# Interleaving the chunk attention of phase 3 with the feed-forward loop of the tile before it

## The chip, the cores and the metric

The kernel runs on the 8 cores of one Trainium2 chip. The batch has 4 sequences of 8192 tokens. Each sequence is given to two cores; one of them works on it in reversed token order, so that each core produces the output of 4096 tokens. The cores do not talk to each other. The metric is the device time of the slowest core in microseconds (us). The engines of a core, by the names of the profile, are PE (TensorE, matrix products), PEld (its weight loads), DVE (VectorE), ACT (ScalarE), POOL (GpSimd) and SP (SyncE, which here only issues transfers).

## The reference, cut to what matters

```python
# mod vectors sh1, sc1, g1, ... come from c
h = h + 0.5 * (1.0 + g1) * _swiglu(_ada_norm(h, norm_ffn1, sh1, sc1), wg1, wu1, wd1)
u = _ada_norm(h, norm_mix, sh2, sc2)
h = h + (1.0 + g2) * _token_mix(u, ...)          # [y_ssd, y_attn] @ w_out
h = h + 0.5 * (1.0 + g3) * _swiglu(_ada_norm(h, norm_ffn2, sh3, sc3), wg2, wu2, wd2)

def _ada_norm(h, gain, shift, scale): return _rms(h) * gain * (1.0 + scale) + shift
def _swiglu(u, wg, wu, wd): return (silu(u @ wg) * (u @ wu)) @ wd      # 1024 -> 2816 -> 1024
```

`_token_mix` joins a bidirectional state-space scan (SSD, chunks of 128 tokens, 8 heads) with windowed attention (128 tokens to each side, 8 query heads on 2 key heads, one sink logit per head) and multiplies the 1024 joined channels by `w_out`.

## The kernel before, in words

**Three phases.** Activations lie as channels on partitions, tokens along the free axis. Phase 1 takes the 16 tiles of 512 tokens through the first feed-forward (FFN) and stores the residual of the own half as X1 and the normed input U2. Phase 2 projects U2, does the convolution, and makes per chunk of 128 tokens what phase 3 needs: CTS, EBD, SBS, YP, SZ, QTS, KTS, VES in DRAM. Phase 3 (from line 699), which the change is about, walks the 8 tiles of 512 tokens of the own half from the last to the first.

**One tile of phase 3 before.** `load_chunk` (line 730) issues the eight loads of a chunk into one of two slots (NB = 2). For each of the four chunks of the tile (lines 747 to 792): two matmuls multiply CTS by the running backward state `hbb` (this will be called the state product); DVE turns it into `yg` and POOL updates the state `hb`; ACT takes the sum of squares (Square), then a square root (Sqrt) and DVE scales the SSD half of `ymix`; then, for each of two key heads, three score blocks are made on PE in three PSUM banks 1 to 3 and exponentiated (Exp) on ACT into PT, and 12 small matmuls multiply PT by the values (the PV product, 65 columns, the last being the denominator); DVE divides into the attention half of `ymix`; eight transposes and one copy on ACT put the chunk into `ymT`. After four chunks, 64 matmuls with `wout` follow (lines 793 to 798), then `norm_tile` (Square of the whole tile on ACT, 8 matmuls with ones, Sqrt, a reciprocal and 16 multiplies on DVE into `u3`), then `ffn_tile`: `ffn_up` (line 366) with 11 steps of 32 matmuls, each step on one pair of gate and up weights (wgb, wub; two slots), Silu on ACT and a product on DVE for each half step; and `ffn_down` (line 386) with 8 steps of 22 matmuls (wdb, two slots) and one DVE add each (line 217 is the helper that records it). Line 801 stores the tile (outT) through POOL.

**What sets the order.** Python calls append operations to one list; `Prog.op` (line 38) finds what each reads and writes, and `finish` (line 76) gives every engine its operations in list order with semaphore waits. An engine never passes a waiting instruction. So where an operation stands in the list is its place in its engine's queue. All loads go through SP, all stores through POOL. Before, the operations of a tile stand one stage after the other: chunks, `wout`, norm, FFN. `ffn_up` and `ffn_down` take a table of hooks, functions called after step s (or before the first, key -1); phase 1 uses them, phase 3 did not.

```python
            xt = xts[tix % 2]; xk = ("x", tix % 2)
            dma(xt, X1v[:, :, ti * 512:(ti + 1) * 512], (), [xk], ("xl3", tix % 2))
            norm_tile(xt, xk, u3, "u3", sq, rstd, 2, sgb)
            ffn_tile(1, xt, xk, u3, "u3", hT, 2, rings)
            dma(outv[:, :, ti * 512:(ti + 1) * 512], xt, [xk], [("out", ti)], ("os", tix % 2))
```

The tile buffer `xt` is one of two, taken in turn: it is loaded, changed in place by the `wout` and down adds, and stored.

Of the kernel before, what the change touches and what calls it, by code (L numbers as in the profile page):

```python
# [155 lines left out]
def build(S, debug=False):  # L156
# [26 lines left out]
    with es:  # L183
# [557 lines left out]
        load_chunk(0)  # L741
        n = 0
        for tix in range(NT3):
            ti = NT3 - 1 - tix
            xt = xts[tix % 2]; xk = ("x", tix % 2)
            dma(xt, X1v[:, :, ti * 512:(ti + 1) * 512], (), [xk], ("xl3", tix % 2))
            for cq in range(4):
                c = order[n]; s = n % NB
                assert c // 4 == ti
                ci = c % 4  # L750
                if n + 1 < len(order): load_chunk(n + 1)
                n += 1
                for g in range(2):
                    mm(ps[0][:, g * 256:(g + 1) * 256], ctl[s][:, g, :], hbb[:, g * 256:(g + 1) * 256], True, True,
                       [("ctl", s), "hbb"], [PSK(0)])
                tt("dve", yt1.rearrange("p (h d) -> p h d", d=64), ps[0][:, 0:512].rearrange("p (h d) -> p h d", d=64),
                   bc(ebl[s][:, 0:8], 2, 64), ALU.mult, [PSK(0), ("ebl", s)], ["yt1"])
# [7 lines left out]
                act(junk, yg, AF.Square, ["yg", "gss"], ["junk", "gss"], accum=gss[:, 0:1])  # L765
                ts("dve", gss[:, 1:2], gss[:, 0:1], 1.0 / 512, EPS, ALU.mult, ALU.add, ["gss"], ["gss1"])
                act(gss[:, 1:2], gss[:, 1:2], AF.Sqrt, ["gss1"], ["gss1"])
                recip(gss[:, 2:3], gss[:, 1:2], ["gss1"], ["gss2"])
                stt("dve", ymix[:, 0:512], yg, gss[:, 2:3], sm[:, O_SNW:O_SNW + 512], ALU.mult, ALU.mult, ["yg", "gss2", "sm"], ["ymix_s"])
                for kvh in range(2):  # L770
                    for blk in range(3):
                        bA = 1 + blk
# [2 lines left out]
                        if blk != 1:
                            mm(ps[bA][:, 0:512], ident_bf, NEGp if blk == 0 else NEGn, False, True, CONSTS, [PSK(bA)])
                        act(PT[blk], ps[bA][:, 0:512], AF.Exp, [PSK(bA)], [("PT", blk)])
                    bV = 4 + kvh
                    for r in range(4):
                        for blk in range(3):  # L780
                            mm(ps[bV][:, r * 65:(r + 1) * 65], PT[blk][:, r * 128:(r + 1) * 128], vel[s][:, blk, kvh * 65:(kvh + 1) * 65],
                               blk == 0, blk == 2, [("PT", blk), ("vel", s)], [PSK(bV)])
# [4 lines left out]
                    tt("dve", ymix[:, 512 + kvh * 256:512 + (kvh + 1) * 256].rearrange("p (r d) -> p r d", d=64), pv3[:, :, 0:64],
                       bc(den[:, kvh * 4:(kvh + 1) * 4], 2, 64), ALU.mult, [PSK(bV), ("den", kvh)], [("ymix_a", kvh)])
                for cc in range(8):
                    tr(psb[6][:, cc * 128:(cc + 1) * 128], ymix[:, cc * 128:(cc + 1) * 128], ident_bf,  # L790
                       ["ymix_s", ("ymix_a", 0), ("ymix_a", 1), "ident"], [PSK(6)])
                cp("act", ymT[:, :, ci * 128:(ci + 1) * 128], psb[6][:, 0:1024].rearrange("p (a b) -> p a b", b=128), [PSK(6)], [("ymT", ci)])
            for m in range(8):
                b = 4 + (m % 2)
                for cc in range(KC):
                    mm(ps[b][:, 0:512], wout[:, cc, m * 128:(m + 1) * 128], ymT[:, cc, :], cc == 0, cc == KC - 1,
                       ["wout"] + [("ymT", i) for i in range(4)], [PSK(b)])
                stt("dve", xt[:, m, :], ps[b][:, 0:512], Gm[:, 8 + m:8 + m + 1], xt[:, m, :], ALU.mult, ALU.add, [PSK(b), "Gm", xk], [xk])
            norm_tile(xt, xk, u3, "u3", sq, rstd, 2, sgb)
            ffn_tile(1, xt, xk, u3, "u3", hT, 2, rings)  # L800
# [82 lines left out]
```

How the kernel before makes its waits and increments, by code:

```python
        def run(e, lst, fin=False):  # L104
            for o in lst:
                for (sem, c) in o.waits: e.wait_ge(sem, c)
                ins = o.fn(e)
                if o.dma: ins.then_inc(o.sem, 16)
                elif o.signal: ins.then_inc(o.sem, 1)
            if fin:
                for (sem, c) in finals: e.wait_ge(sem, c)
```

## Time and profile before

| | us |
|---|---|
| runs of the kernel before, median of 2 | 6062.85 (5961.28 and 6164.43) |
| the profiled execution, its own time | 5825.31 |
| its span (first to last instruction, slowest core) | 5823.8 |
| spans of its 8 cores | 5791.1 to 5823.8 |
| tile stores of phase 3, first and last issue | 4216.2 and 5814.6 (7 periods of 228.3) |

The page gives the busy time of each engine, the span in 40 slices and the chain of work that ended last. Its shares are means over three phases of different kinds, so the change is read from the stretch of phase 3 alone. "Idle before" is time in which an engine had nothing running before an instruction, and the arrow names what ended it. PEclk is the share of its full clock of 2.4 GHz that PE was granted: 1.00, or 0.50 (1.2 GHz), or a mean of the two.

### The profile page before, as it was taken

To read this page: it belongs to the slowest core of one execution; us is meant where nothing else is said; L and a number is where in the kernel's file an instruction comes from. 1 tells how busy PE (TensorE), PEld (TensorE's weight loads), DVE (VectorE), ACT (ScalarE), POOL (GpSimd) and SP (SyncE) were. 2 spreads that over 40 slices of the span, in tenths; PEclk is the share of its full clock that TensorE was granted. 3 is DMA by queue.
4 is the path that set the end of the run, shared out by engine and by line. 5 is a ranking of instruction groups with operands and counts; after the bars stand their busy time and mean duration, and the time that the engine had idled before them with its cause. 6 is when DMAs were issued, how large, how long until landed. Compare 5 with 4: busy or idle time off the path is not lost.

```text
span 5823.8 us, 64955 instructions; the slowest of 8 cores (5791.1 to 5823.8 us)
## 1 busy us (share of the span) xinstructions
PE 4372.9 (75%) x22578; PEld 2237.1 (38%) x22578; DVE 1888.8 (32%) x3420; ACT 1492.0 (26%) x2330; POOL 305.1 (5%) x396
## 2 busy tenths in 40 slices
PE   8839399999999999846555555554867858758778
PEld 8814144444444444324433333332323323323323
DVE  0013133433434334321145455443232232232222
ACT  0012022221222221122344444444132132221221
POOL 0010000000000000000011111111000000000000
PEclk9999699999999999978877777775977968869779
DMA  8888755555544545320011111103424324234233
GB/s 197 157 148 184 146 185 174 175 194 176 188 162 164 182 154 178 112 57 23 23 34 36 37 38 39 33 30 92 139 75 141 98 95 147 93 100 153 84 111 120
DMA packets 335422, 680.77 MB, mean 117 GB/s; under 512 B 84480, under 2 KB 176640, under 8 KB 335104
## 3 DMA queue, kind: packets, MB, share of 16 engines
q1 hardware_dynamic: 216624, 555.01, 30.0%
q0 software_dynamic: 118480, 121.61, 10.1%
q8 instruction: 189, 3.10, 0.2%
q14 instruction: 129, 1.06, 0.1%
HBM read 637.91 MB, written 114.71 MB: 129 GB/s over the span
## 4 chain that ended last, share of the span: by engine, by line
PE 59%; DMA 15%; DVE 11%; ACT 7%; issue 6%; POOL 0%; SPq 0%; DVEq 0%; ACTq 0%; POOLq 0%
PE ps L195 58%; DVE warena L208 8%; DMA wgb<-wg 4%; DMA wub<-wu 4%; DMA warena<-wgb 3%; ACT warena L205 3%; ACT warena L221 3%; DMA wdb<-wd 2%; ACT L205 1%; DVE warena L214 1%; PE ps L198 1%; DMA warena<-wdb 1%; DVE warena L229 1%; DVE warena L226 0%; SPq L236 0%
## 5 line engine op out<-in xcount | busy, mean ns | idle before, releaser
L195 PE MATMUL ps<-warena 128*128 128x512 bf16 (+5 forms) x18664 | 3812.6, 364 | 917.1 <-ACT warena L205 316.4
L195 PEld LDWEIGHTS ps<-warena 128*128 128x128 bf16 x18664 | 1804.4, 102 | 2874.9 <-issue 1264.2
L208 DVE TENSOR_TENSOR warena<-ps,warena 128x512 bf16<-128x512 f32 (+2 forms) x656 | 433.9, 663 | 1541.5 <-PE ps L195 1470.2
L205 ACT ACTIVATE warena<-ps 128x512 f32<-128x512 f32 (+1 forms) x880 | 508.8, 597 | 1570.5 <-PE ps L195 1560.9
L208 DVE TENSOR_TENSOR warena<-warena 128x512 f32<-128x512 f32 (+5 forms) x968 | 586.0, 625 | 363.2 <-ACT warena L221 329.6
L205 ACT ACTIVATE warena<-warena 128x2 f32<-128x2 f32 (+6 forms) x279 | 224.7, 816 | 972.7 <-DVE warena L217 566.7
L205 ACT ACT_TABLE_LOAD x245 | 314.3, 1283 | 469.3 <-DVE warena L214 257.4
L217 DVE SCALAR_TENSOR_TENSOR warena<-ps,carena,warena 128x512 f32<-128x512 f32 x256 | 192.3, 751 | 708.0 <-PE ps L195 708.0
L221 ACT ACTIVATE warena<-ps 128x260 bf16<-128x260 f32 (+7 forms) x519 | 267.8, 529 | 522.5 <-PE ps L195 330.2
L195 PE MATMUL ps<-carena,warena 128*128 128x1 f32 (+3 forms) x2240 | 326.7, 283 | 94.1 <-ACT warena L205 40.1
L195 PEld LDWEIGHTS ps<-carena,warena 128*128 128x128 f32 (+1 forms) x2240 | 300.7, 220 | 110.1 <-issue 103.7
L198 PE MATMUL ps<-carena,warena 128*64 128x128 bf16 (+1 forms) x962 | 117.6, 281 | 275.8 <-DVE warena L208 253.0
L195 PE MATMUL ps<-warena,carena 128*128 128x512 bf16 (+2 forms) x584 | 138.9, 354 | 153.3 <-ACT warena L205 138.0
L208 DVE TENSOR_TENSOR warena<-ps,carena 128x256 f32<-128x256 f32 (+1 forms) x128 | 34.6, 291 | 663.7 <-PE ps L195 663.7
L198 PEld LDWEIGHTS ps<-carena,warena 128*64 128x64 bf16 (+1 forms) x962 | 86.7, 133 | 310.3 <-issue 309.2
L214 DVE TENSOR_SCALAR warena<-warena,carena 128x512 bf16<-128x512 f32 x320 | 175.2, 547 | 36.5 <-DVE warena L208 3.6
L229 DVE RECIPROCAL warena<-warena 128x4 f32<-128x4 f32 (+2 forms) x136 | 150.4, 1106 | 82.0 <-ACT warena L205 74.7
L205 ACT ACTIVATE warena<-ps,carena 128x256 bf16<-128x256 f32 x224 | 106.3, 474 | 204.7 <-PE ps L195 189.3
L195 PEld LDWEIGHTS ps<-warena,carena 128*128 128x128 bf16 (+1 forms) x584 | 68.1, 118 | 203.1 <-issue 173.4
L221 ACT ACTIVATE carena<-carena 128x512 bf16<-128x512 f32 x33 | 20.6, 624 | 336.3 <-POOL carena L208 335.7
L208 DVE TENSOR_TENSOR warena<-carena,warena 128x512 bf16<-128x512 bf16 (+1 forms) x160 | 101.6, 685 | 0.0
L221 ACT ACTIVATE warena<-warena 128x512 bf16<-128x512 f32 (+1 forms) x97 | 50.5, 521 | 157.3 <-DVE warena L208 157.3
(55 smaller groups left out, 678.6 us busy)
## 6 DMA issues: line engine op xcount, KB each, us to landing
warena<-wgb SPq DMA_DIRECT2D x264, 512.0 KB, 3.9
warena<-wub SPq DMA_DIRECT2D x264, 512.0 KB, 4.6
warena<-wdb SPq DMA_DIRECT2D x192, 704.0 KB, 5.2
warena<-w_ada SPq DMA_DIRECT2D x9, 4096.0 KB, 22.1
warena<-xT SPq DMA_DIRECT2D x16, 2048.0 KB, 13.2
X<-warena POOLq DMA_DIRECT2D x8, 2048.0 KB, 8.3
U<-warena POOLq DMA_DIRECT2D x16, 1024.0 KB, 12.0
warena<-X SPq DMA_DIRECT2D x8, 2048.0 KB, 10.1
```

Of the source, the lines that this page charges most:

```text
L195: P.op("pe", lambda e: e.matmul(out, lhsT, rhs, start=start, stop=stop), r, w)
L198: P.op("pe", lambda e: e.transpose(out, in_, ident_), r, w)
L205: P.op("act", lambda e: e.activation(out=out, in_=in_, func=func, **kw), r, w)
L208: P.op(eng, lambda e: e.tensor_tensor(out=out, in0=in0, in1=in1, op=op), r, w)
L214: P.op(eng, lambda e: e.tensor_scalar(out=out, in0=in0, scalar1=s1, scalar2=s2, op0=op0, op1=op1), r, w)
L217: P.op(eng, lambda e: e.scalar_tensor_tensor(out=out, in0=in0, scalar=scalar, in1=in1, op0=op0, op1=op1), r, w)
L221: P.op("act", lambda e: e.activation(out=out, in_=in_, func=AF.Copy), r, w)
L229: P.op("dve", lambda e: e.reciprocal(out=out, in_=in_), r, w)
```

## The change

The body of one tile is cut into 50 functions: per chunk 12 (`s0` with the chunk loads of the next chunk and the state product up to Square; `s1` with Sqrt; `s1b`; three scores, PV, three scores, PV; `s6` with the transposes) and two for `wout`; a further 7 make the norm. Those of tile t+1 are handed as hooks to the FFN of tile t: five of the 50 after each of the up steps 0 to 9, and one of the norm's after each of the down steps 0 to 6. Only the first tile's are run ahead of its FFN. The PSUM banks 0 to 5 are the FFN's, so the attention has two banks left: BY = 6 for the state product, PV and even `wout` blocks, BA = 7 for all scores, the transposes and odd `wout` blocks. The load of the next tile's `xt` (`p3_loadx`) now stands ahead of the FFN of the current tile. The norm has its own two scratch buffers (ntm3).

```diff
+        BY = 6; BA = 7
-                    for blk in range(3):
-                        bA = 1 + blk
-                        mm(ps[bA][:, 0:512], ktl[s][0:64, blk, kvh * 128:(kvh + 1) * 128], qtl[s][0:64, kvh * 512:(kvh + 1) * 512],
-                           True, blk == 1, [("ktl", s), ("qtl", s)], [PSK(bA)])
...
+            def mk_scores(kvh, blk):
+                def f():
+                    mm(ps[BA][:, 0:512], ktl[s][0:64, blk, kvh * 128:(kvh + 1) * 128], qtl[s][0:64, kvh * 512:(kvh + 1) * 512],
+                       True, blk == 1, [("ktl", s), ("qtl", s)], [PSK(BA)])
+                    if blk != 1:
+                        mm(ps[BA][:, 0:512], ident_bf, NEGp if blk == 0 else NEGn, False, True, [], [PSK(BA)])
+                    act(PT[blk], ps[BA][:, 0:512], AF.Exp, [PSK(BA)], [("PT", blk)])
+                return f
...
+            for kvh in range(2):
+                for blk in range(3): st.append(mk_scores(kvh, blk))
+                st.append(mk_pv(kvh))
...
+        def tile_pre_stages(tix):
...
+            for cq in range(4):
+                st += chunk_stages(tix * 4 + cq)
...
+            st.append(mk_o((0, 1, 2, 3))); st.append(mk_o((4, 5, 6, 7)))
+            st.append(lambda: norm_a(xt, xk, sq, "sq"))
+            st.append(lambda: norm_b(sq, "sq", BY))
+            st.append(lambda: norm_c1(rstd, "rstd", BY))
+            st.append(lambda: norm_c2(rstd, "rstd"))
+            st.append(lambda: norm_c2r(rstd, "rstd"))
+            st.append(lambda: norm_c3(xt, xk, u3, "u3", rstd, "rstd", 2, ntm3, NTK3, (0, 1, 2, 3)))
+            st.append(lambda: norm_c3(xt, xk, u3, "u3", rstd, "rstd", 2, ntm3, NTK3, (4, 5, 6, 7)))
+            return st
...
+        load_chunk(0)
+        p3_loadx(0)
+        for f in tile_pre_stages(0): f()
+        for tix in range(NT3):
...
+            if tix + 1 < NT3:
+                p3_loadx(tix + 1)
+                stg = tile_pre_stages(tix + 1)
+                n_norm = 7
+                pre = stg[:-n_norm]; post = stg[-n_norm:]
+                slots_u = list(range(11)); slots_d = [-1, 0, 1, 2, 3, 4, 5, 6]
+                tgt = [("u", k) for k in slots_u] + [("d", -1)]
+                per = -(-len(pre) // len(tgt))
+                for i, f in enumerate(pre):
+                    kind, k = tgt[i // per]
+                    (hu if kind == "u" else hd).setdefault(k, []).append(f)
+                for i, f in enumerate(post):
+                    hd.setdefault(slots_d[1 + i], []).append(f)
+            ffn_up(1, u3, "u3", hT, rings, hu)
+            ffn_down(1, xt, xk, hT, 2, rings, hd)
             dma(outv[:, :, ti * 512:(ti + 1) * 512], xt, [xk], [("out", ti)], ("os", tix % 2))
```

**How instructions move.** In the rows below, names beginning with d_ are semaphores of single load or store streams, epe, eact, edve and epool those of the engines; "waits" lists what the instruction waits for.

SP, the end of one tile's FFN before (the last down weights, then the next tile's `xt`, X, and its first chunk loads):

```order
L236 DMA warena<-X 128x8x512 [waits d_64]
L236 DMA warena<-CTS 128x256 [waits d_54]
L236 DMA warena<-EBD 128x16 [waits d_55,edve_67,epool_68]
L236 DMA warena<-SBS 128x512 [waits d_56,epool_68]
L236 DMA warena<-YP 128x512 [waits d_57,edve_67]
```

and SP at the same place in the change:

```order
L236 DMA warena<-wdb 128x2816 [waits d_21,epe_65]
L236 DMA warena<-X 128x8x512 [waits edve_67,d_64]
L236 DMA warena<-wgb 128x2048 [waits d_14]
L236 DMA warena<-wub 128x2048 [waits d_15]
L236 DMA warena<-CTS 128x256 [waits d_54]
L236 DMA warena<-EBD 128x16 [waits d_55,epool_68]
```

Before, X waited for a store stream whose last store was two tiles old, and the first up weights stood 32 chunk loads further on; now X waits (edve_67) for the last down add of the tile that is just ending and (d_64) for the store of that tile, since it goes into the same buffer, and the first up weights of the next FFN step stand behind it.

SP in the change around up step 2, the chunk loads of `s0` (before, up weights followed each other here):

```order
L236 DMA warena<-wub 128x2048 [waits d_15,epe_65]
L236 DMA warena<-CTS 128x256 [waits d_45,epe_65]
L236 DMA warena<-EBD 128x16 [waits d_46,edve_67,epool_68]
L236 DMA warena<-SBS 128x512 [waits d_47,epool_68]
L236 DMA warena<-YP 128x512 [waits d_48,edve_67]
L236 DMA warena<-SZ 128x512 [waits d_49,edve_67]
L236 DMA warena<-QTS 64x1024 [waits d_50,epe_65]
L236 DMA warena<-KTS 64x3x256 [waits d_51]
L236 DMA warena<-VES 128x3x130 [waits d_52,epe_65]
L236 DMA warena<-wgb 128x2048 [waits d_16]
```

The weights of step 3 now stand behind VES, which waits (epe_65) for the second PV product of the chunk that used the slot.

PE, the scores and the first PV product of a chunk before:

```order
L195 MATMUL ps<-carena,warena 128x256 [waits d_45,eact_66]
L195 MATMUL ps<-carena,warena 128x256
L195 MATMUL ps<-warena 128x512 [waits d_51,d_50]
L195 MATMUL ps<-carena 128x512
L195 MATMUL ps<-warena 128x512 [waits eact_66]
L195 MATMUL ps<-warena 128x512
L195 MATMUL ps<-carena 128x512
L195 MATMUL ps<-warena 128x65 [waits eact_66,d_52,edve_67]
```

and in the change, from the end of up step 0 to the first PV product:

```order
L195 MATMUL ps<-warena 128x512 x23
L195 MATMUL ps<-carena,warena 128x256 [waits d_45]
L195 MATMUL ps<-carena,warena 128x256
L195 MATMUL ps<-warena 128x512 [waits d_51,d_50]
L195 MATMUL ps<-carena 128x512
L195 MATMUL ps<-warena 128x512 [waits eact_66]
L195 MATMUL ps<-warena 128x512 [waits d_16]
L195 MATMUL ps<-warena 128x512 x7
L195 MATMUL ps<-warena 128x512 [waits d_17,edve_67]
L195 MATMUL ps<-warena 128x512 x15
```

The second score matmul (waits eact_66) now needs the Exp of the first, which shares its bank, and the matmuls of up step 1 (from d_16) stand behind it.

## Rows read from the trace of the kernel before

**Rows 1.** Stretches of one tile: attention, wout, norm, FFN; then one chunk (columns above them).

```profile
core 7: us, PE busy (x) PEld busy (x) DVE busy (x) ACT busy (x) POOL busy (x), PEclk, DMA share, GB/s
4443.32:4512.44 69.12, 32.85 (x175) 13.16 (x176) 23.39 (x53) 33.36 (x52) 11.16 (x9) 0.54 0.38 117
4512.44:4528.47 16.03, 16.03 (x64) 6.66 (x64) 5.26 (x7) 0.00 (x0) 0.00 (x0) 0.87 0.00 0
4528.47:4553.04 24.57, 3.16 (x9) 0.97 (x9) 14.05 (x19) 5.53 (x3) 0.00 (x0) 0.68 0.00 0
4553.04:4672.06 119.02, 116.83 (x528) 51.85 (x529) 20.48 (x29) 14.42 (x23) 0.00 (x0) 0.98 0.46 152
...
4478.45:4495.11 16.66, 8.59 (x47) 3.35 (x46) 5.49 (x13) 8.34 (x13) 1.50 (x1) 0.50 0.28 74
```

**Rows 2.** Waits of PE over seven tiles: total us, times, longest.

```profile
PE ps L195 <- ACT warena L205: 242.4, 112, 9.0
```

**Rows 3.** Timeline of a chunk and the norm: start us, duration us, engine, instruction, idle before.

```profile
4495.11 0.63 PE L195 MATMUL ps<-carena,warena 128*128 128x256 bf16 x2
...
4499.51 1.28 ACT L205 ACT_TABLE_LOAD   x1 [0.34 <-DVE warena L214]
...
4501.03 1.28 ACT L205 ACT_TABLE_LOAD   x1
...
4502.32 1.57 ACT L205 ACTIVATE warena<-ps 128x512 bf16<-128x512 f32 x3
...
4506.73 0.61 PE L195 MATMUL ps<-carena 128*128 128x512 bf16 x1
...
4507.49 0.60 ACT L205 ACTIVATE warena<-ps 128x512 bf16<-128x512 f32 x1 [0.37 <-PE ps L195]
4508.23 0.71 PE L195 MATMUL ps<-warena 128*128 128x65 bf16 x10 [0.75 <-ACT warena L205]
...
4510.16 1.01 PE L198 MATMUL ps<-carena,warena 128*128 128x128 bf16 x8 [1.23 <-DVE warena L208]
...
4539.31 3.35 DVE L229 RECIPROCAL warena<-warena 128x512 f32<-128x512 f32 x1 [2.10 <-ACT warena L205]
```

**Rows 4.** Timeline of SP's issues: last chunk load, first up weights, two steps later on.

```profile
4493.16 0.38 SPq L236 DMA_DIRECT2D warena<-VES  x1
...
4493.64 0.43 SPq L236 DMA_DIRECT2D warena<-wgb  x1
...
4567.61 0.32 SPq L236 DMA_DIRECT2D warena<-wgb  x1
...
4574.52 0.32 SPq L236 DMA_DIRECT2D warena<-wgb  x1
```

**Rows 5.** The view of wgb in phase 3, its last line.

```profile
DMA to landing us min/median/max: 3.1/3.3/6.6
```

**Rows 6.** Timeline of a tile's end: last add, store issue; then the store's landing.

```profile
4443.27 0.75 DVE L217 SCALAR_TENSOR_TENSOR warena<-ps,carena,warena 128x512 f32<-128x512 f32 x1 [4.00 <-PE ps L195]
...
4444.59 0.92 POOL L236 DMA_DIRECT2D outT<-warena  x1 [191.41 <-DVE warena L217]
...
DMA to landing us min/median/max: 7.5/8.5/8.6
```

**Rows 7.** Loads issued between 4661 and 4664 us, median landing; then a stretch with DMA full.

```profile
warena<-X SPq DMA_DIRECT2D x1, 2048.0 KB, 12.5
...
warena<-CTS SPq DMA_DIRECT2D x1, 64.0 KB, 12.2
...
4665.00:4671.00 6.00, 4.82 (x24) 2.00 (x22) 0.75 (x1) 0.00 (x0) 0.00 (x0) 1.00 1.05 389
```

**Rows 8.** Granted clock in stretches of 2 us: after idle, and at the start of wout.

```profile
4448.00:4450.00 2.00, 0.00 (x0) 0.00 (x0) 0.96 (x3) 1.26 (x4) 1.53 (x3) 0.59 1.01 401
...
4514.44:4516.44 2.00, 2.00 (x6) 0.76 (x5) 0.25 (x1) 0.00 (x0) 0.00 (x0) 0.50 0.00 0
4516.44:4518.44 2.00, 2.00 (x10) 0.84 (x9) 0.65 (x2) 0.00 (x0) 0.00 (x0) 0.95 0.00 0
```

More of the change, by code:

```diff
@@ L707, in build @@
         sgb = [WA.alloc([512], F32) for _ in range(2)]
+        ntm3 = [WA.alloc([512], F32) for _ in range(2)]
+        NTK3 = (("ntm3", 0), ("ntm3", 1))
         wgu = [(WA.alloc([KC, 256], BF16), WA.alloc([KC, 256], BF16)) for _ in range(2)]
@@ L739, in load_chunk, with chunk_stages, s0 @@
             dma(vel[s], VES[c:c + 3].rearrange("b p n -> p b n"), (), [("vel", s)], ("l_ve", s))
[L741 to L750, printed above, removed]
+        def chunk_stages(n):
+            c = order[n]; s = n % NB; ci = c % 4
+            st = []
+            def s0():
                 if n + 1 < len(order): load_chunk(n + 1)
-                n += 1
                 for g in range(2):
[L754 to L757, printed above, removed]
+                    mm(ps[BY][:, g * 256:(g + 1) * 256], ctl[s][:, g, :], hbb[:, g * 256:(g + 1) * 256], True, True,
+                       [("ctl", s), "hbb"], [PSK(BY)])
+                tt("dve", yt1.rearrange("p (h d) -> p h d", d=64), ps[BY][:, 0:512].rearrange("p (h d) -> p h d", d=64),
+                   bc(ebl[s][:, 0:8], 2, 64), ALU.mult, [PSK(BY), ("ebl", s)], ["yt1"])
                 tt("dve", yt1, yt1, ypl[s], ALU.add, ["yt1", ("ypl", s)], ["yt1"])
@@ L765, in build, with s1, s1b @@
                 act(junk, yg, AF.Square, ["yg", "gss"], ["junk", "gss"], accum=gss[:, 0:1])
+            st.append(s0)
+            def s1():
                 ts("dve", gss[:, 1:2], gss[:, 0:1], 1.0 / 512, EPS, ALU.mult, ALU.add, ["gss"], ["gss1"])
                 act(gss[:, 1:2], gss[:, 1:2], AF.Sqrt, ["gss1"], ["gss1"])
+            st.append(s1)
+            def s1b():
                 recip(gss[:, 2:3], gss[:, 1:2], ["gss1"], ["gss2"])
-                stt("dve", ymix[:, 0:512], yg, gss[:, 2:3], sm[:, O_SNW:O_SNW + 512], ALU.mult, ALU.mult, ["yg", "gss2", "sm"], ["ymix_s"])
@@ L770, in build @@
-                for kvh in range(2):
-                    for blk in range(3):
-                        bA = 1 + blk
-                        mm(ps[bA][:, 0:512], ktl[s][0:64, blk, kvh * 128:(kvh + 1) * 128], qtl[s][0:64, kvh * 512:(kvh + 1) * 512],
-                           True, blk == 1, [("ktl", s), ("qtl", s)], [PSK(bA)])
[L775 to L778, printed above, removed]
+                stt("dve", ymix[:, 0:512], yg, gss[:, 2:3], sm[:, O_SNW:O_SNW + 512], ALU.mult, ALU.mult, ["yg", "gss2"], ["ymix_s"])
@@ new lines, in chunk_stages @@
+            st.append(s1b)
+            def mk_scores(kvh, blk):
[6 more added lines that the diff above has]
+                return f
@@ L789, in build @@
-                for cc in range(8):
[L790 to L798, printed above, removed]
@@ L799, in build, with s6 @@
[L799 to L800 removed]
+                       bc(den[:, kvh * 4:(kvh + 1) * 4], 2, 64), ALU.mult, [PSK(BY), ("den", kvh)], [("ymix_a", kvh)])
+                return f
+            for kvh in range(2):
+                for blk in range(3): st.append(mk_scores(kvh, blk))
+                st.append(mk_pv(kvh))
+            def s6():
+                for cc in range(8):
+                    tr(psb[BA][:, cc * 128:(cc + 1) * 128], ymix[:, cc * 128:(cc + 1) * 128], ident_bf,
+                       ["ymix_s", ("ymix_a", 0), ("ymix_a", 1)], [PSK(BA)])
+                cp("act", ymT[:, :, ci * 128:(ci + 1) * 128], psb[BA][:, 0:1024].rearrange("p (a b) -> p a b", b=128), [PSK(BA)], [("ymT", ci)])
@@ new lines, in chunk_stages, with p3_x, mk_o, f @@
+            st.append(s6)
+            return st
+        def p3_x(tix): return xts[tix % 2], ("x", tix % 2)
+        def tile_pre_stages(tix):
+            ti = NT3 - 1 - tix
+            xt, xk = p3_x(tix)
+            st = []
+            for cq in range(4):
+                st += chunk_stages(tix * 4 + cq)
+            def mk_o(ms):
+                def f():
+                    for m in ms:
+                        b = BY if m % 2 == 0 else BA
+                        for cc in range(KC):
+                            mm(ps[b][:, 0:512], wout[:, cc, m * 128:(m + 1) * 128], ymT[:, cc, :], cc == 0, cc == KC - 1,
+                               ["wout"] + [("ymT", i) for i in range(4)], [PSK(b)])
+                        stt("dve", xt[:, m, :], ps[b][:, 0:512], Gm[:, 8 + m:8 + m + 1], xt[:, m, :], ALU.mult, ALU.add, [PSK(b), xk], [xk])
+                return f
+            st.append(mk_o((0, 1, 2, 3))); st.append(mk_o((4, 5, 6, 7)))
[6 more added lines that the diff above has]
+            st.append(lambda: norm_c3(xt, xk, u3, "u3", rstd, "rstd", 2, ntm3, NTK3, (4, 5, 6, 7)))
+            return st
```

17 lines of the change are left out of this document (12 added, 5 removed).

## The prediction

> **What bounds the kernel now.** I read the page first, whose 40 slices show PE near full through phase 1 and at 5 to 9 tenths later, then cut one tile of phase 3 into its stages with the view of stretches [rows 1]. The reader is to see that the four stages follow each other: 69.1 us of attention in which PE is busy 32.9 us, at a mean clock of 0.54; 16.0 us of `wout`; 24.6 us of norm with PE busy 3.2; and 119.0 us of FFN with PE busy 116.8 at 0.98. So 69.1 + 16.0 + 24.6 = 109.7 us of a tile's 228.3 are ahead of its FFN, and little of that is matrix work. The view of waits says for whom PE waits in seven tiles: 242.4 us, in 112 waits, for ACT [rows 2]. The timeline of one chunk shows the chain: from the state product (4495.11) through DVE, Square, two table loads and Sqrt to the first Exp at 4502.32 [rows 3]. What bounds phase 3 outside the FFN is this latency, not an engine's load.
>
> Seven of the eight tiles lose the serial stage in the change; the first keeps it. The sum is made against the profiled execution, 5825.3 us. The two runs shown beside it have a median of 6062.85, 4.1% more; the forecast is in the frame of the profile.
>
> **1. The serial stage goes.** 7 tiles x 109.7 us, less the matrix work, which now stands in the FFN's PE queue. At full clock a 512-column matmul of the FFN takes 0.216 us: two up weights are issued 4574.52 - 4567.61 = 6.91 us apart [rows 4], which is 32 matmuls. `wout` has 64 (13.8 us), the norm 8 (1.7). A chunk has PE busy 8.59 us at clock 0.50 [rows 1]; half would be 4.3, but not all of it scales, so I take 4.6, times four is 18.4. Together 33.9 us. Net: -75.8 per tile. The FFN also starts without the ramp that its first matmuls have now, -2.4 (worked out in 4).
>
> **2. Waits of PE inside the slots.** A slot is what is hooked behind one up step: five functions of a tile's 50. PE is in order, so each wait there delays the next up step. Three prices, from rows 3:
> - score to next score, now in one bank: the score at 4506.73 ends at 4507.34, its Exp starts 0.15 later, lasts 0.60, and PE resumes 0.14 after it: 0.89.
> - the same right after a Silu, which needs another table: plus 1.28, so 2.17. PV as the successor covers 0.12 of either with its first two matmuls.
> - transposes after PV: 1.23, and `wout` after the copy that follows them about 1.3 (the same kind of hand-over, with a copy of 1.02).
> From the state product's end to the first Exp the chain is 4502.32 - 4495.74 = 6.6.
> Slot 0 (s0, s1, s1b, two scores): 6.6, plus 0.4 because DVE first finishes the FFN's product, plus 0.74 for the Exp, less 0.43 for the first score: 7.3. Slot 1: 2.05 + 0.89 + 0.89 = 3.8. Slot 2: 1.2. Slot 3: 2.17 + 0.89 + 0.77 = 3.8. Slot 4: 2.17 + 0.77 + 1.23 = 4.2. Slot 5 begins with Sqrt, so two table loads on the path: 4.3 + 0.89 = 5.2. Slot 6: 3.8. Slot 7: nothing waits on PE. Slot 8: ACT is still at slot 7's chain and the Silus behind it: about 0.8 + 4.1 + 0.77 + 0.89 = 6.6. Slot 9: 2.05 + 1.23 + 1.3 = 4.5. Sum 40 us per tile. Bounds: 30 if ACT is further ahead in slots 0, 5 and 8 than I think, 55 if DVE's and POOL's work stretches the chains. The FFN's banks give slack: PE may finish the next step while ACT is behind. ACT's own load, even with some 25 table loads of 1.28 a tile, stays under half of the tile, so it is late, not full.
>
> The Trainium skill speaks against such mixing: "ScalarE: Activation LUTs", section "What ACT_TABLE_LOAD costs", puts a switch of set at 2.66 us, a load of 1.28 and a drain of 1.38. The trace has the same load, but no drain behind it: Exp starts 0.01 us after the load at 4501.03 has ended [rows 3]. By the row a switch is 1.28 and the sum stands; by the skill's figure it would be the third rival below.
>
> **3. Weights late after slots 2 and 4.** `load_chunk` in `s0` now stands between the up weights on SP. Its last load, VES, waits for the second PV product of the chunk that used the slot, and in slots 2 and 4 that product is in the very same slot. The next weights are issued about 0.5 after it (VES 4493.16, wgb 4493.64) [rows 4] and land 3.3 after that [rows 5], some 3.9 to 4.4 after the PV; PE has 2.1 us of work and waits in between. So 2.2 a time, 4.4 per tile. In slot 7 the PV lies one slot back and the up step covers it; in slot 0 nothing is waited for.
>
> **4. The clock.** In attention PE is granted 0.50; with PE idle it falls (0.59 in 4448 to 4450, no matmul there) and it came back only some 4 us into the dense `wout` that began at 4512.44 (0.50 until 4516.4, then 0.95) [rows 8]. A return costs what the dense matmuls lose: 4512.44 to 4516.6 at half is about 2.1; the FFN's start, 119.0 against 114, minus small waits, agrees with 2.4. With waits of 4 to 7 us in slots 0, 5 and 8 the clock surely falls; with 3.8 spread over a 6 us slot it probably does. I take 7 of 10 slots x 2.4 = 17, plus 2 for slot work done at half: 19 per tile. Ends: 5 (slots 0 and 8 alone) and 27 (all ten).
>
> **5. The tile's end.** Now X of the next tile stands ahead of the first up weights on SP, and it waits for the store of the tile that is ending. From the last matmul (T): the norm's 16 multiplies now lie between the down adds on DVE. They are 14.05 less the reciprocal's 3.35 and about 1 for the rest, so 10 us [rows 1, 3], in two halves of 5 against 4.75 per down step, so the last add ends at about T + 3.0, not T + 0.9. The store is issued 0.57 after an add (4444.02 to 4444.59) [rows 6], lands 8.5 later [rows 6]: T + 12.1. Then X and, behind it, the weights. That they come in line is seen where CTS, 64 KB, took 12.2 us just behind X's 12.5 [rows 7]. At 389 GB/s [rows 7] X and one weight load, 2.6 MB, take 6.7, plus about 2 to start: T + 21. PE waits 21 us and pays a return of the clock: 23.4. This is at six ends (tile 0's X goes to the other, fresh buffer; the last tile loads none). Ends: 14 if the weights pass X, 28 if X takes its 12.5. Before, the up weights had landed long before the FFN.
>
> **6. The first tile.** Run ahead alone, its scores share one bank at half clock. Per key head three Exps are no longer behind one another but between the matmuls: about 2.3 more, 8 times: +18.5. The last FFN starts about 2 later for its `u3`: +2.
>
> POOL's own work and the loads of chunks do not reach the path: they are issued a slot or more ahead.
>
> **Sum.** Per tile: -109.7 + 33.9 - 2.4 + 40 + 4.4 + 19 = -14.8; x 7 = -104. Ends: 6 x 23.4 = +140. First and last: +20.5. Total +57: 5825 + 57 = about 5882 us, 1.0% slower.
>
> **The rivals.**
> - Faster: the clock holds through the slots and the waits are at their lower end. Per tile -109.7 + 33.9 - 2.4 + 30 + 2 + 5 = -41, x 7 = -288; ends 6 x 16 = +96; +20: 5653. For it: phase 1 has hooks too and runs near full. Against: its hooks contain no chain of PE, ACT and PE. Chance 0.12.
> - Slower: the clock. PE is granted 0.50 through the whole attention although it is busy half of the time [rows 1]. If a slot's own work runs at half (+18 in place of 2) and every up step begins with a return (24), term 4 is 42 in place of 19: +161, 6043. It decides from 27 per tile on, where 2% is passed. Chance 0.22.
> - A switch of table costs on the path about twice the load, because ACT must first empty when Silus and Exps alternate: 10 switches on the path x 1.28 x 7 = +90: 5972. Against: the row shows 0.01 after a load [rows 3]. Chance 0.05. (By the drain that the Trainium skill gives in "ScalarE: Activation LUTs", "What ACT_TABLE_LOAD costs", it would be 10 x 1.38 x 7 = +97, an estimate from that page.)
> - The weights pass X on the queue, or the store is quicker: 6 x 7 less, 5840. Against: CTS behind X. Chance 0.11.
>
> **How the numbers follow.** The forecast has 0.50, with a range of its own of 5790 to 5980. A measurement of this kernel tells about 2% from no change, which is 5709 and 5942. Forecast: 0.36 within, 0.13 slower, 0.01 faster. First rival 0.12 faster. Second 0.20 slower, 0.02 within. Third 0.04 slower, 0.01 within. Fourth 0.10 within, 0.01 faster. Sums: 0.14, 0.49, 0.37. All lower ends together give about 5650, all upper ones about 6110; 5740 to 6040 leaves out some 2 in 10.
>
> **What would show it.** In the changed trace: PE waits for DMA of the up weights, six times about 21 us, with X issued just before them and after the store's landing; PE waits for ACT some 280 us over seven tiles; 160 to 180 table loads in place of 70; a tile period near 230 us, granted clock in the up loop between 0.7 and 0.9. A period under 210 refutes terms 2 and 4, ends without a gap refute 5.

## The result and the profile after

The changed kernel takes 1.0159 times the kernel before, with a 95% interval from 1.0143 to 1.0176: 1.6% slower. Its executions took 5922 to 5935 us, those of before beside them 5829 to 5848 (the medians over all executions are 6123 and 5842). In a part of the executions of every kernel here the cores of one half of the chip, or of both, show a lower granted clock and the time is longer, so such executions are left out of the times and ratios given here and below, and stretches and timelines are read on cores without it. The profiled execution took 5922.4 us. Core 0 of it is read here, beside the rows of before, which are of core 7.

The page of the slowest core, core 6, shows the two sums in which the change is seen at once: the same matrix work, and 105 more table loads (before: 245).

```profile
span 5920.8 us, 64667 instructions; the slowest of 8 cores (5890.7 to 5920.8 us)
...
PE 4426.4 (75%) x22578; PEld 2252.4 (38%) x22578; DVE 1870.4 (32%) x3420; ACT 1634.0 (28%) x2435; POOL 302.1 (5%) x396
...
L205 ACT ACT_TABLE_LOAD x350 | 449.1, 1283 | 1068.8 <-PE ps L195 707.4
```

Next, one tile in stretches, on core 0 of the change: the wait at the tile's end, the up steps with the five functions behind each, the down steps, and the whole from store to store (columns as in [rows 1]).

```profile
core 0: us, PE busy (x) PEld busy (x) DVE busy (x) ACT busy (x) POOL busy (x), PEclk, DMA share, GB/s
4566.60:4588.22 21.62, 0.00 (x0) 0.03 (x1) 2.56 (x5) 0.00 (x0) 3.22 (x3) 0.55 0.71 264
4588.22:4749.00 160.78, 116.63 (x515) 48.32 (x516) 35.38 (x74) 65.64 (x87) 7.17 (x6) 0.82 0.30 98
4749.00:4808.87 59.87, 56.53 (x262) 25.43 (x260) 25.21 (x35) 7.89 (x6) 0.00 (x0) 0.99 0.22 73
4569.93:4808.87 238.94, 173.16 (x776) 73.78 (x776) 60.59 (x108) 73.54 (x93) 10.39 (x9) 0.84 0.32 108
```

The four stages of [rows 1] are gone; what was serial lies in the up loop. But the tile takes 238.94 us, store to store, against 228.3, and PE is busy 173.16 of them at a mean granted clock of 0.84. The other 65.8 us are waits. The waits of PE from the first FFN to the end answer to [rows 2]:

```profile
PE ps L195 <- ACT warena L205: 233.8, 126, 7.6
PE ps L195 <- DMA warena<-wgb: 158.3, 20, 21.7
PE ps L198 <- DVE warena L208: 28.4, 21, 1.6
```

So the waits for ACT, which hooking was to hide under the FFN, are nearly all still there (242.4 before), and one for DMA is new. What has gone is the wait of PE for the norm's multiplies on DVE ahead of each FFN, in the same view of before:

```profile
PE ps L195 <- DVE warena L214: 116.4, 7, 16.6
```

In the change only the first FFN, whose norm runs ahead of it, still waits so (16.64). The 116.4 us gained there are less than the 158.3 that the weights now cost. The timeline shows where each stands: first the end of a tile, then slots (what is hooked behind one up step), most with the first wait of PE behind an up step (columns as in [rows 3]).

```profile
4562.76 3.83 PE L195 MATMUL ps<-warena 128*128 128x512 bf16 x17
4568.63 0.74 DVE L217 SCALAR_TENSOR_TENSOR warena<-ps,carena,warena 128x512 f32<-128x512 f32 x1
4569.93 0.92 POOL L236 DMA_DIRECT2D outT<-warena  x1 [138.09 <-DVE warena L217]
4577.52 0.37 SPq L236 DMA_DIRECT2D warena<-X  x1
4577.99 0.52 SPq L236 DMA_DIRECT2D warena<-wgb  x1
4578.61 0.37 SPq L236 DMA_DIRECT2D warena<-wub  x1
4588.22 9.26 PE L195 MATMUL ps<-warena 128*128 128x512 bf16 x32 [21.63 <-DMA warena<-wgb]
...
4605.97 9.52 PE L195 MATMUL ps<-warena 64*128 64x512 bf16 x34 [7.63 <-ACT warena L205]
...
4615.89 1.28 ACT L205 ACT_TABLE_LOAD   x1 [1.70 <-PE ps L195]
4617.18 0.60 ACT L205 ACTIVATE warena<-ps 128x512 bf16<-128x512 f32 x1
4617.92 0.78 PE L195 MATMUL ps<-warena 128*128 128x65 bf16 x11 [2.06 <-ACT warena L205]
...
4633.49 0.61 PE L198 MATMUL ps<-carena,warena 128*128 128x128 bf16 x8 [1.52 <-DVE warena L208]
...
4636.62 9.07 PE L195 MATMUL ps<-warena 128*128 128x512 bf16 x33 [2.31 <-DMA warena<-wgb]
...
4648.13 0.37 PE L195 MATMUL ps<-warena 64*128 64x512 bf16 x1 [2.12 <-ACT warena L205]
...
4662.85 0.37 PE L195 MATMUL ps<-warena 64*128 64x512 bf16 x1 [2.17 <-ACT warena L205]
...
4670.08 9.61 PE L195 MATMUL ps<-warena 128*128 128x512 bf16 x33 [2.26 <-DMA warena<-wgb]
...
4683.93 0.37 PE L195 MATMUL ps<-warena 64*128 64x512 bf16 x1 [3.92 <-ACT warena L205]
...
4712.04 0.37 PE L195 MATMUL ps<-warena 64*128 64x512 bf16 x1 [1.05 <-ACT warena L221]
...
4712.57 7.39 PE L195 MATMUL ps<-warena 128*128 128x512 bf16 x33
...
4722.62 0.58 PE L195 MATMUL ps<-warena 64*128 64x512 bf16 x1 [2.66 <-ACT warena L205]
...
4743.65 31.67 PE L195 MATMUL ps<-warena 128*128 128x512 bf16 x140 [1.26 <-ACT warena L221]
```

PE's last matmul ends at 4566.6 (4562.76 + 3.83). The last add starts at 4568.63, the store is issued at 4569.93, X at 4577.52 and the weights just behind it; PE resumes at 4588.22. The transfers issued there have these landing times (median us, last figure):

```profile
outT<-warena POOLq DMA_DIRECT2D x1, 2048.0 KB, 7.5
warena<-X SPq DMA_DIRECT2D x1, 2048.0 KB, 9.1
warena<-wgb SPq DMA_DIRECT2D x1, 512.0 KB, 10.0
warena<-wub SPq DMA_DIRECT2D x1, 512.0 KB, 10.8
```

Before, the store landed after 8.5 us [rows 6], X after 12.5 [rows 7], and wgb after 3.3 [rows 5], three times sooner than behind X.

### The profile page after: what moved, and what is told of

Its sections match the earlier page's. It is cut to its first block, busy times and chain, and to the rows that moved or that the text cites. A ratio compares the mean times of both kernels' runs of the same rounds, so it can differ in the third digit from the quotient of the medians.

```text
span 5920.8 us, 64667 instructions; the slowest of 8 cores (5890.7 to 5920.8 us)
## 1 busy us (share of the span) xinstructions
PE 4426.4 (75%) x22578; PEld 2252.4 (38%) x22578; DVE 1870.4 (32%) x3420; ACT 1634.0 (28%) x2435; POOL 302.1 (5%) x396
## 4 chain that ended last, share of the span: by engine, by line
PE 59%; DMA 17%; DVE 9%; ACT 7%; issue 6%; DVEq 0%; SPq 0%; ACTq 0%; POOL 0%; POOLq 0%
PE ps L195 58%; DVE warena L208 7%; DMA warena<-wgb 5%; DMA wgb<-wg 4%; DMA wub<-wu 4%; ACT warena L221 3%; ACT warena L205 3%; DMA wdb<-wd 2%; ACT L205 2%; DVE warena L214 1%; DMA outT<-warena 1%; PE ps L198 1%; DVE warena L226 0%; DVEq L106 0%; SPq L236 0%
## 5 line engine op out<-in xcount | busy, mean ns | idle before, releaser
L195 PE MATMUL ps<-warena 128*128 128x512 bf16 (+5 forms) x18664 | 3904.5, 369 | 998.1 <-ACT warena L205 359.3
L195 PEld LDWEIGHTS ps<-warena 128*128 128x128 bf16 x18664 | 1831.9, 104 | 3037.8 <-issue 1540.6
L205 ACT ACTIVATE warena<-ps 128x512 f32<-128x512 f32 (+1 forms) x880 | 516.7, 597 | 1350.6 <-PE ps L195 1339.9
L208 DVE TENSOR_TENSOR warena<-warena 128x512 f32<-128x512 f32 (+5 forms) x968 | 573.4, 612 | 364.3 <-ACT warena L221 331.0
L205 ACT ACTIVATE warena<-warena 128x2 f32<-128x2 f32 (+6 forms) x279 | 224.7, 817 | 874.9 <-DVE warena L217 446.9
L221 ACT ACTIVATE warena<-ps 128x260 bf16<-128x260 f32 (+7 forms) x519 | 267.5, 529 | 512.2 <-PE ps L195 332.7
L205 ACT ACTIVATE warena<-ps,carena 128x256 bf16<-128x256 f32 x224 | 106.1, 473 | 205.3 <-PE ps L195 189.9
L208 DVE TENSOR_TENSOR warena<-carena,warena 128x512 bf16<-128x512 bf16 (+1 forms) x160 | 101.6, 685 | 0.0
L221 ACT ACTIVATE warena<-warena 128x512 bf16<-128x512 f32 (+1 forms) x97 | 50.5, 521 | 157.4 <-DVE warena L208 157.4
L236 POOL DMA_DIRECT2D U<-warena x16 | 14.3, 892 | 1341.6 <-DVE warena L214 1341.6
```

Source lines behind the costliest of these rows:

```text
L195: P.op("pe", lambda e: e.matmul(out, lhsT, rhs, start=start, stop=stop), r, w)
L205: P.op("act", lambda e: e.activation(out=out, in_=in_, func=func, **kw), r, w)
L208: P.op(eng, lambda e: e.tensor_tensor(out=out, in0=in0, in1=in1, op=op), r, w)
L221: P.op("act", lambda e: e.activation(out=out, in_=in_, func=AF.Copy), r, w)
L236: P.op(eng, lambda e: e.dma_start(out=out, in_=in_), r, w, stream=stream)
```

## The experiments

The theory is the prediction's: the tile pays the store, X and weights in line (term 5), one PSUM bank for all scores (term 2), weights behind VES (term 3), and the clock after each gap (term 4). The rivals are in each expectation. Each edit is against the changed kernel. Where a kernel has no interval, the times of single executions or of single cores of its profile are given.

**X issued later (e1_x_late).**

```diff
-                p3_loadx(tix + 1)
...
+                hu[3].insert(0, lambda t=tix + 1: p3_loadx(t))
```

> The load of the next tile's X is issued inside the hook of up step 3 instead of ahead of the FFN; nothing else moves. The change stands at 1.016 of the kernel before (about 5925 us beside 5832). Theory (terms 5 and 4): the 21.6 us that PE waits for wgb at six tile ends is only the chain store, X, weights on SP's queue. With X out of the way the up weights have landed long before, the wait falls under 3 us and the clock need not come back after it (2.4): 6 x (21.6 + 2.4 - 1) = -138, about 5787 us, ratio 0.992. Rival A: X, 2 MB, now collides with the weights of steps 4 and 5 and makes them late by up to 6.7 us: six times 4 back, ratio 0.996 to 0.999, with new waits for wgb or wub near slots 4 and 5. Rival B: the ends wait for something else right behind (the last multiply into u3, chunk loads): 8 us or more stays, ratio 1.002 or above.

Core 0 went from 5890.7 to 5760.2 us, -130.5 (of it 123.9 from the first score of phase 3 on, and 124 to 125 on cores 0 and 1), and its tile periods from 237.0 to 240.7 down to 216.6 to 220.4. The profiled execution took 5842.4 us, set by cores 2 and 3 at a mean granted clock of 0.857 and 0.856 against 0.872 on core 0; there is no ratio with an interval, so the gain is read from cores, not from the kernel's time. The timeline of PE at a tile's end and in the slot behind it:

```profile
4978.38 7.07 PE L195 MATMUL ps<-warena 128*128 128x512 bf16 x31 [0.92 <-DVE warena L214]
4993.93 10.04 PE L195 MATMUL ps<-warena 64*128 64x512 bf16 x34 [7.63 <-ACT warena L205]
```

The 21.6 us are gone; 0.92 for the last norm multiply is left. The 31 matmuls behind it take 7.07 instead of 9.26 for 32, so the clock did not have to come back there; behind the wait of 7.63 in slot 0 it did (34 in 10.04). Waits for wgb fell from 154.1 to 33.5 us between 4240 us and the end. Those 33.5 are the two per tile of slots 2 and 4, about 25 in the change (154.1 less 6 x 21.6): X costs the weights some 9 us in all where it now stands, as rival A has it, against 24 forecast there. The theory holds, rival B falls, and rival A holds for those 9 us.

**VES issued later (e2_vel_later).**

```diff
-            dma(vel[s], VES[c:c + 3].rearrange("b p n -> p b n"), (), [("vel", s)], ("l_ve", s))
...
             def mk_pv(kvh):
                 def f():
+                    if kvh == 0 and n + 1 < len(order): load_vel(n + 1)
```

> The load of VES for the next chunk is issued with the first PV product of the current chunk instead of among the chunk loads, so that no load ahead of the weights waits for a PV product of the same slot. Theory (term 3): the wait for wgb in slot 2 (2.48 us) goes, and of that in slot 4 (2.11) most, 1.2 to 2, since QTS still waits there for a score that lies two functions earlier. 7 x 4.0 = -28 us, ratio 1.011. Rival: weights are late for another reason (DMA time of the chunk's own loads ahead of them): both waits stay above 1.5 us and the ratio stays at 1.015 to 1.017.

The ratio is 1.014 with an interval from 1.0039 to 1.0241, too wide to decide by itself. In the timeline of core 2 the up step behind slot 2 starts without a wait for weights (2.31 in the change), and the one behind slot 4 keeps 1.39 of 2.26:

```profile
4851.37 7.39 PE L195 MATMUL ps<-warena 128*128 128x512 bf16 x33
...
4862.06 0.58 PE L195 MATMUL ps<-warena 64*128 64x512 bf16 x1 [2.98 <-ACT warena L205]
...
4884.84 9.12 PE L195 MATMUL ps<-warena 128*128 128x512 bf16 x33 [1.39 <-DMA warena<-wgb]
```

On cores 0 to 3 PE's waits for wgb from 4100 us to the end fell from between 158 and 168 us to between 134 and 140, some 25 less, with 28 expected. Phase 3, from the first score to the issue of the last store, fell on these cores by 7.5, 10.0, 29.3 and 17.0 us, 16 in the mean. So term 3 is right in its place and in the size of its waits, but the time gives back only a part, and scatters over the cores. One reason is in the rows: the wait for ACT behind that up step grew from 2.12 to 2.98 us.

**Scores in three banks (e3_three_banks).**

```diff
-        BY = 6; BA = 7
+        BY = 6; BA = 7; BS = (4, 5, 7)
...
-                    act(PT[blk], ps[BA][:, 0:512], AF.Exp, [PSK(BA)], [("PT", blk)])
+                    act(PT[blk], ps[BS[blk]][:, 0:512], AF.Exp, [PSK(BS[blk])], [("PT", blk)])
```

> The three score blocks go to PSUM banks 4, 5 and 7 (4 and 5 are used by the FFN only in its down steps) instead of all to bank 7. Theory (term 2): most of the 40 us that PE waits in a tile's slots is there because a score must wait for the Exp of the one before in its bank. Slot 0 (7.6) has no wait left, slot 5 (4.8) neither; PV after the third Exp keeps about 2 to 2.5 in slots 1, 3, 4, 6, 8, 9, the transposes and wout keep 1.2 each: about 20 us of 40 stay. 7 x -20 = -140, with some of the clock back -10 to -30, and the first tile about -15: 5740 to 5770 us, ratio 0.985 to 0.990; PE waits for the Exp line near 110 to 140 us in seven tiles in place of 206 (and of 33 in one tile about 15). Rival: the chain of 6.6 us in slot 0 holds up ACT's queue, so the next step's Silus come late and PE waits for them at the FFN's banks instead: half of it returns, ratio near 1.002.

The ratio is 0.979, interval 0.972 to 0.986: about 5724 us, a larger gain than was expected. In slot 0 the second score follows without a wait, 34 matmuls take 7.72 us in place of 9.52, and only the PV product waits, in the next slot:

```profile
4950.94 7.72 PE L195 MATMUL ps<-warena 64*128 64x512 bf16 x34
...
4963.44 1.25 PE L195 MATMUL ps<-warena 128*128 128x65 bf16 x11 [4.12 <-ACT warena L205]
...
4980.57 4.80 PE L195 MATMUL ps<-warena 128*128 128x512 bf16 x15 [2.66 <-DMA warena<-wgb]
```

The waits for the Exp line between 4240 us and the end are 91.8 us, 206.7 in the change. A tile of core 0 took 215.00 us, -23.9. Some matmul records of that tile are missing (761 for 776), so the split is read on core 1, where they are complete, as the mean of six tiles: PE's waits fell from 65.9 to 47.0 us and its busy time from 174.8 to 168.7, about three quarters waits and one quarter clock. The rival, Silus that come late at the FFN's banks, does not show. Seven tiles at 23.9 make 167 us; the edit gives the first tile its three banks back as well, which is term 6 (19 us). The single score bank alone turns the change from a gain into a loss.

**Idle filled (e5_fill and e6_fill_full).** Matmuls whose product nobody reads keep PE busy where it waits 7.6 and 21.6 us.

```diff
+                    if kvh == 0 and blk == 0 and n % 4 == 0 and n > 0: fill(24)
...
+            if 0 < tix < NT3 - 1: fill(76)
```

> Matmuls whose product nobody reads are added into bank 4: 24 behind the first score of a tile's first chunk (5.2 us at full clock, where PE waits 7.6) and 76 ahead of the first up step of tiles 1 to 6 (16.4 us, where it waits 21.6). They keep PE busy and shorten no wait. Theory (term 4): idle costs the clock, and each return costs about 2.4 us; 13 returns fewer are -31 us, ratio 1.011, and the granted clock of the steps right after these two places is 1.00 or close to it. Rival A: the clock is lost through the small waits of the other slots anyway, nothing is given back: ratio 1.015 to 1.017. Rival B: the added matmuls run at 1.2 GHz, where 24 take 10.4 us and 76 take 33, and lengthen both places: up to 7 x 2.8 + 6 x 11 = +86, ratio up to 1.03.

One execution counts: 5919.4 us beside 5827 to 5887 (median 5832), 1.015, which is no gain, as rival A has it. But the timeline (core 4) shows why this doesn't decide:

```profile
4562.56 16.57 PE L195 MATMUL ps<-carena 128*128 128x512 bf16 x76
4584.27 9.30 PE L195 MATMUL ps<-warena 128*128 128x512 bf16 x32 [5.15 <-DMA warena<-wgb]
...
4602.06 9.39 PE L195 MATMUL ps<-warena 64*128 64x512 bf16 x34 [2.45 <-ACT warena L205]
```

The fill ran at full clock (76 in 16.57 us) and stopped 5.15 and 2.45 us too early, and the up steps behind it are as slow as without it. So the second kernel has `fill(34)` and `fill(98)`.

> As the kernel with 24 and 76 added matmuls whose product nobody reads, but 34 (7.3 us) and 98 (21.1 us), so that almost nothing is left of the waits of 7.6 and 21.6: with 24 and 76 there stayed 2.4 and 5.2 us without work, the granted clock fell to 0.59 and 0.66 behind them, and the tile period was no shorter (240 to 242). Theory (term 4): without a gap the clock stays at 1.00, 13 returns of 2.4 us go: -31 us beside the change, ratio 1.011, tile period 239.5 - 4.8 = 234.7 us. Rival: the clock falls although PE is kept busy, or the added matmuls end late and hold up what follows: period 239 to 242, ratio 1.016 to 1.02.

It took 5916.7 us beside 5841 and 5845, 1.012 to 1.013. Phase 3, first score to last store, fell by 17 to 26 us on cores 0 to 3 (core 1: from 1902.4 to 1878.8), where 31 were expected, and the tiles of core 1 took 235.3 to 237.2 us, one 240.6. The timeline of core 1:

```profile
4564.46 21.32 PE L195 MATMUL ps<-carena 128*128 128x512 bf16 x98
4587.85 7.11 PE L195 MATMUL ps<-warena 128*128 128x512 bf16 x32 [2.08 <-DMA warena<-wgb]
...
4603.47 7.71 PE L195 MATMUL ps<-warena 64*128 64x512 bf16 x34 [0.30 <-ACT warena L205]
...
4613.61 0.78 PE L195 MATMUL ps<-warena 128*128 128x65 bf16 x11 [2.06 <-ACT warena L205]
```

The same up steps now take 7.11 in place of 9.26 and 7.71 in place of 9.52: a return of the clock costs 2.15 and 1.81 us. Where slot 1 begins to wait (4613.61), the granted clock falls again, to 0.50 from 4616 to 4620 us. This is the clean measurement of one return of term 4: real, and about 2.0 a time, not 2.4.

**The first tile in three banks (e8_first_tile).**

```diff
+        def BSC(n, blk): return 1 + blk if n < 4 else BA
...
-                    act(PT[blk], ps[BA][:, 0:512], AF.Exp, [PSK(BA)], [("PT", blk)])
+                    act(PT[blk], ps[BSC(n, blk)][:, 0:512], AF.Exp, [PSK(BSC(n, blk))], [("PT", blk)])
```

> The first tile's scores, which run ahead of any FFN, go to banks 1, 2 and 3 as before; all later tiles stay as in the change. Theory (term 6): the first tile's serial stage takes 122.2 us instead of 102.9 (core 0, first score to first FFN matmul) only because its three scores share a bank; it falls back to 103 to 105, and the tile periods stay at 239. Rival: the hand-over of banks 6 and 7 between state product, PV, transposes and wout costs as much (the stage stays above 112).

The first score and the first FFN matmul on core 1:

```profile
3960.76 0.58 PE L195 MATMUL ps<-warena 64*128 64x512 bf16 x1 [10.71 <-DMA warena<-KTS]
...
4063.93 8.88 PE L195 MATMUL ps<-warena 128*128 128x512 bf16 x32 [16.63 <-DVE warena L214]
```

They are 103.2 us apart. On cores 0 to 3 this stage takes 102.6 to 103.2 us, in the change it took 120.9 to 122.2 and before 101.6 to 102.9, and the tile periods stay (238.8 to 243.6): term 6 is the shared bank, to within 1 us. The execution took 5934.4 us, set by cores 4 to 7 at a mean granted clock of 0.851 to 0.855, against 0.862 to 0.864 on the others, so its time says nothing of the edit; phase 3 is 14 to 20 us shorter on cores 0 to 3.

**All three edits (e4_all_three).** The edits of X, VES and banks together.

> The three edits together: X issued in up step 3, VES issued with the first PV product, scores in banks 4, 5 and 7. On undisturbed cores they were worth alone: X late 5890.7 to 5760.2 on core 0, -130 us; VES late about -25 in phase 3; three banks 5890.7 to 5696.9, -194. If they add up, because each takes another wait: 5925 - 349 = 5576 us, ratio 0.956. Rival: they overlap, since a clock that has already been lost to a wait is lost only once, and since the up weights, no longer stopped behind X, now meet X on the way: 60 to 80 us less gained, ratio 0.967 to 0.970.

It took 5557 to 5570 us beside 5841 and 5845, 0.951 to 0.954: they add up, and a little more. A tile takes 185 to 191 us.

**Stages dealt out by hand (e7_slots, e9_state_first).** On top of these, two slots per chunk, each PV product ahead of the scores in its slot, and the state product in bank 4:

```diff
+                sl[k] += q[0:2] + q[3:6]
+                sl[k + 1] += q[2:3] + q[6:10]
+                sl[k + 2] += q[10:11]
+                sl[k + 3] += q[11:12]
+            sl[10] += stg[48:50]
```

> As all three edits together, and the stages dealt out by hand instead of five to a slot: two slots per chunk, a PV product always first in its slot, so that a whole up step (7 us) lies between the third score and the product that needs its Exp; the transposes one slot behind the second PV; wout in the slot of up step 10; the state product in bank 4, scores in 5, 4 and 7. Theory (term 2): some 16 us of waits per tile are left with three banks alone (91.8 + 24.6 + 7.6 us in seven tiles and the first); of these at most 5 stay, -11 x 7 = -77, and three returns of the clock per tile go with them, -50: about 5450 us, ratio 0.935, granted clock in the up loop 0.95 or more. Rival: ACT cannot finish the chain of 6.6 us, three Exps and the Silus within one up step, so PE waits at the PV and at the FFN's banks instead: ratio 0.950 to 0.957 as with all three edits.

It took 5350.6 and 5366.7 us beside 5841 and 5845: 0.915 to 0.919, better than expected. Two tiles in stretches, core 0:

```profile
4566.85:4724.46 157.61, 147.80 (x773) 67.11 (x772) 57.61 (x108) 67.76 (x90) 10.60 (x9) 1.00 0.51 164
4724.46:4884.28 159.82, 150.00 (x780) 67.90 (x779) 57.85 (x108) 67.76 (x90) 10.15 (x10) 0.99 0.51 162
```

The clock is 1.00, and the matrix work of a tile at full clock can be read off: 147.8 us. ACT's busy time, 67.8, is not far from that of the change, 73.5: it was never ACT's load. The last kernel puts the state product ahead of the PV product that shares its slot (`sl[k] = q[0:1] + sl[k] + q[1:2] + q[3:6]`).

> As the kernel with the stages dealt out by hand (5350.6 us beside 5840.8), but in the slots where a second PV product and the next chunk's state product meet, the state product stands first, so that DVE has read bank 4 before the second score wants it. There PE waits 0.75 to 1.26 us four times a tile for DVE. Theory: three of the four go, 3.8 x 7 = -26 us, about 5325 us, ratio 0.912, tile period 155 to 156 in place of 158 to 160. Rival: DVE does the state chain first and divides the PV product later, so the transposes or the Exps come late by as much: period 158 to 160, ratio 0.916.

It took 5328.8 and 5332.0 us beside a median of 5831, 0.914, with tiles of 156.5 to 159.7. In a tile of core 0 the three waits for DVE of 1.26 fell to between 0.38 and 0.71, and the two waits of 1.07 for the transposes' copy grew to 1.38. Some 20 us of the 26 came; the rest went as the rival has it. This is the fastest version, ahead of the kernel before and of the change.

## Why the prediction was right or wrong

The direction was right, and nearly every wait that was forecast is found in the trace where it was put. The sum was 36 us too low: 1.0% slower forecast, 1.6% measured (1.0159 x 5825 = 5918, where 5882 was forecast). The step that failed is term 4, the clock, in its size: 23.0 us per tile in place of 19, 28 us in seven tiles.

Phase 3 itself, from the first score to the end, takes 1906 to 1912 us on cores 0 to 3, 75 to 81 more than on cores 0 to 3 of before (1831), where +57 was forecast. The other 12 to 18 us of the 93 lie outside that comparison. Phase 3 starts between 3964 and 3995 us on the cores of before and between 3969 and 4004 in the change, 5 us later in the mean, although the code ahead of it is the same; no run separates the rest.

- **Term 1**, matrix work of a tile 114 + 33.9 = 147.9: measured 147.8 in the tile of e7_slots at clock 1.00. Right. The sum took the FFN with 116.6 in place of 114, though, and so kept 2.6 us of its small waits beside the waits counted in terms 2 and 3.
- **Term 2**, 40 us of waits in the slots: 39.6. By slot: 7.6, 3.8, 1.5, 3.7, 4.2, 4.8, 3.9, 1.1, 4.3, 4.6. Two slots were misread. Slot 7 was to have nothing: the next score shares bank 7 with the transposes, and waits 1.05 for their copy. Slot 8 was to have 6.6: its first wait is 2.66, not 0.8 + 4.1. The two errors cancel in part, so that the sum fits to 0.4 us is luck. (The 280 us that PE was to wait for ACT in seven tiles are 233.8 for L205 and 16.2 for L221, and 28.4 for DVE.)
- **Term 3**, 4.4 for weights in slots 2 and 4: 2.31 + 2.26 = 4.6, and e2_vel_later takes away 3.2 of it.
- **Term 4**, the step that failed, in size and not in kind. The tile's busy time is 173.2 - 147.8 = 25.4 us above that at full clock; forecast were 19 + 2.4 = 21.4. A return is cheaper than I took it (1.8 to 2.15 in e6_fill_full against 2.4), but up steps begin below full clock behind nearly every slot and not behind 7 of 10 (9.52, 9.07 and 9.61 us in the rows above, about 7.1 at full clock; only behind slot 7 do 33 matmuls take 7.39). How much of the rest is slot work done at half was not measured by itself. So the term is 25.4 - 2.4 = 23.0, midway between the 19 taken and its upper end of 27.
- **Term 5**, 21 us at six ends: 21.6. The chain of that term in its own figures: store issued 3.3 us after the last matmul (3.6), landing 7.5 later (8.5), then X and the weights 10.7 (8.7, the transfer and its start). Two steps come 1.3 us earlier and one 2.0 later, so the close fit is in part luck. The weights do come in line behind X, as forecast: X lands at 4586.6, wgb at 4588.0 and wub at 4589.4, in the order of issue and 1.4 apart each, and 0.52 MB at the 389 GB/s of [rows 7] take 1.35. What was too short is the start: of X's 9.1 us, 5.4 are transfer at that rate and 3.7 are not, where 2 were taken.
- **Term 6**, +18.5: +19.3. The first hooked FFN, which has no wait at its end, takes 222.7 us in place of 119.4 + 94.9 = 214.3, 8 more than by the terms. Some 2 of these are a ramp that the sum had taken out for all seven tiles (-2.4): this FFN still starts behind a wait, and its first up step takes 9.34 us.

```profile
4106.80 9.34 PE L195 MATMUL ps<-warena 128*128 128x512 bf16 x32 [16.64 <-DVE warena L214]
```

The other 6 are not split.

Together: clock +4.0, waits +0.4, double count -2.7 make 1.7 us per tile, 10 in the six tiles behind such an end; the first hooked FFN has 8 and the first tile 1. These 19 are what phase 3 took beyond the +57 (18 to 24). Without the double count, which hides some 19 us of term 4 in seven tiles, the forecast would have been further off: that too is luck.

The rivals. "Clock lost in whole slots" (6043) was the nearest in kind, since term 4 erred its way, by 4 of its 23 us per tile. "The clock holds" did not happen, but e7_slots shows what it is worth. The table switch: the trace has 183 loads in phase 3 on core 0 (160 to 180 forecast, 80 before), each 1.28 us, with the Exp starting 0.01 us after one (4615.89 + 1.28, 4617.18). The Trainium skill, "ScalarE: Activation LUTs", section "What ACT_TABLE_LOAD costs", has a drain of 1.38 us per switch beside the load; this trace does not show it, nor do the waits leave room for it (2.17 = 0.89 + 1.28), so here the measured 1.28 stands. "Weights pass X" did not happen either: wgb landed 1.4 us behind X, and PE waited 21.6 us for it.

A period under 210 us was to refute terms 2 and 4: the period is 239. That the change with three score banks has 215 shows how close the change stood to the other verdict: the places of X and VES and the score banks decide 6.5% together (1.016 to 0.951), and where the slots are cut, with the state product's move to bank 4, another 3.5%.

## What to carry to other kernels

Hooking latency-bound work into a dense loop hides only the waits that have dense work between producer and consumer in the queue of the in-order engine: a slot with score, Exp and next score in one bank carries its wait along. Cut the slots at the hand-overs (consumer first in the next slot), give each step in flight a bank of its own, and look at every load that moves with the stage: what it waits for is now waited for by the weights queued behind it. In this kernel the clock then came for free (1.00 in e7_slots), since gaps, not load, had cost it.

## What the runs showed of the hardware that I had not expected

- Short waits can cost the clock as surely as long ones. After 2.45 us without work in e5_fill, 34 matmuls took 9.39 us, nearly as behind 7.63 us in the change (9.52). The length of the wait alone does not decide it. In e6_fill_full 32 matmuls behind a wait of 2.08 us took 7.11 us, which is full clock, and behind one of 2.06 us the granted clock fell to 0.50. Ahead of both stood over 20 us of matmuls with no gap above 0.3 us; behind the first came 32 more, behind the second slot work with two more waits of 0.89.
- With most gaps closed to about 1 us, the granted clock stayed at 0.99 to 1.00 through whole tiles (e7_slots). The clock's share, 25.4 us per tile in the change, is as large as what one of the edits gave (23.9 for the score banks).
